# The second stage's decay products on TensorE: a plain 32-bit product, or two one-cycle passes on an exact high part and a rest

## The diff under test

GpSimd now multiplies `upto` by the rates' high part (rounded to the one-cycle format, F32R) and by the rest, in two instructions for each head, into two buffers that lie over `x`. TensorE adds up, for each of the two banks, a pass on the high and a pass on the rest, with a copy of `after` in that format as weights. VectorE makes that copy, the high part and the rest once, behind the copies of the rates out of the bank.

```diff
--- before.py
+++ after.py
@@ -1146,7 +1146,12 @@
         norm = s.sb("norm", [P, T])
 
         a_buf = x[:, 0:A_SLOTS, 0:NT * P].rearrange("p j (t i) -> p j t i", i=P)
-        b_early = Scope(nc, ctx, "prj", gap_at).sb("b_early", [P, BLK, BLK])
+        gap = Scope(nc, ctx, "prj", gap_at)
+        b_early = gap.sb("b_early", [P, BLK, BLK])
+        after_r = gap.sb("after_r", [P, P], F32R)
+        rate_hi, rate_lo = [gap.sb(n, [P, H, NT], F32R) for n in ("rate_hi", "rate_lo")]
+        x_r = Scope(nc, ctx, "prj", gap_at - 4 * KC * T).sb("x_r", [P, KC, T], F32R)
+        lu_hi, lu_lo = [x_r[:, j:j + A_SLOTS, 0:NT * P].rearrange("p j (t i) -> p j t i", i=P) for j in (0, A_SLOTS)]
         hp = s.sb("head_params", [2 * H, 2])
         na = s.sb("neg_rate", [2 * H, 1])
 
@@ -1166,6 +1171,7 @@
         lu_ready, dec_done, dec_read, kk_done, b_ready = [s.sem(n) for n in ("lu_ready", "dec_done", "dec_read", "kk_done", "b_ready")]
         b_stored = [s.sem(f"b_stored{p}") for p in range(A_SLOTS)]
         own_h, own_x, gc_ready = s.sem("own_h"), s.sem("own_x"), s.sem("gc_ready")
+        rate_split = s.sem("rate_split")
         block = s.block()
 
         def const(name, n=P):
@@ -1242,10 +1248,12 @@
                     if i == 0:
                         pool.wait_ge(own_x, 1)
                         pool.wait_ge(own_h, 1)
+                        pool.wait_ge(rate_split, 3)
                     if i >= A_SLOTS:
                         pool.wait_ge(b_stored[i % A_SLOTS], 32 * (i // A_SLOTS))
-                    pool.tensor_tensor(a_buf[:, i % A_SLOTS, :, :], const("upto").unsqueeze(1).broadcast_to([P, NT, P]),
-                                       per_token[:, 0, i, 0:NT].unsqueeze(2).broadcast_to([P, NT, P]), ALU.mult).then_inc(lu_ready, 1)
+                    for lu, rate in ((lu_hi, rate_hi), (lu_lo, rate_lo)):
+                        pool.tensor_tensor(lu[:, i % A_SLOTS, :, :], const("upto").unsqueeze(1).broadcast_to([P, NT, P]),
+                                           rate[:, i, :].bitcast(F32).unsqueeze(2).broadcast_to([P, NT, P]), ALU.mult).then_inc(lu_ready, 1)
             flow.substitute(pool, b_early[:, :, :], 0, range(BLK - 1))
             flow.substitute(pool, flow.b_late[:, :, :], 1, range(SUB_FIRST))
             pool.wait_ge(own_h, 1)
@@ -1271,13 +1279,15 @@
 
             def head_b(i):
 
-                pe.wait_ge(lu_ready, i + 1)
+                pe.wait_ge(lu_ready, 2 * (i + 1))
                 if i == 0:
                     pe.wait_ge(prep_act, 4)
                 else:
                     pe.wait_ge(dec_read, i)
                 for q, d_bank in enumerate((turned, decays)):
-                    mm = pe.matmul(d_bank[:, :], const("after"), a_buf[:, i % A_SLOTS, 4 * q:4 * q + 4, :].rearrange("p t i -> p (t i)"), start=True, stop=True)
+                    for lu in (lu_hi, lu_lo):
+                        mm = pe.matmul(d_bank[:, :], after_r[:, :], lu[:, i % A_SLOTS, 4 * q:4 * q + 4, :].rearrange("p t i -> p (t i)"),
+                                       start=lu is lu_hi, stop=lu is lu_lo)
                 mm.then_inc(dec_done, 1)
                 pe.wait_ge(k_ready, i + 1)
                 pe.wait_ge(sq_logged, min(i + 2, H))
@@ -1453,6 +1463,11 @@
                 dve.tensor_copy(per_token[:, r, :, 0:NT], by_head[:, part, 0:NT, r])
                 ins = dve.tensor_copy(per_token[0:TAIL, r, :, NT], by_head[0:TAIL, part, NT, r])
             ins.then_inc(prep, 1)
+            dve.wait_ge(prep, 2)
+            dve.tensor_copy(after_r[:, :], const("after")).then_inc(rate_split, 1)
+            dve.tensor_copy(rate_hi[:, :, :], per_token[:, 0, :, 0:NT]).then_inc(rate_split, 1)
+            dve.wait_ge(rate_split, 2)
+            dve.tensor_tensor(rate_lo[:, :, :], per_token[:, 0, :, 0:NT], rate_hi[:, :, :].bitcast(F32), ALU.subtract).then_inc(rate_split, 1)
 
             def unit_length(i):
                 dve.wait_ge(unit_ready, i + 1)
```

## What the kernel has to compute

```python
beta = jax.nn.sigmoid(b_raw.astype(f32))
log_a = -jnp.exp(a_log.astype(f32)) * jax.nn.softplus(a_raw.astype(f32) + dt_bias.astype(f32))
...
g = jnp.cumsum(log_a, axis=-1)
diff = g[..., :, None] - g[..., None, :]
dec_strict = jnp.exp(jnp.where(strict, diff, -jnp.inf))
a_kk = beta[..., :, None] * jnp.einsum('bnhid,bnhjd->bnhij', k, k) * dec_strict
```

## Baseline

| what | value |
|---|---|
| timed runs, median (three runs: 1470.63, 1471.83, 1553.3) | 1471.83 us |
| span of the profiled execution, slowest core | 1466.8 us |
| spans of the 8 cores | 1457.3 to 1466.8 us |
| busy over the span: TensorE matmul, VectorE, ScalarE, GpSimd | 96%, 52%, 32%, 31% |
| decay products (line 1280): records, mean | 32, 592 ns |
| their spread matrix on GpSimd (line 1247): instructions, busy from 740 to 962 us | 8, 15.7 us |

### Its profile

One profiled execution on the slowest core, in us unless ns is written; L12 is line 12 of the kernel. 1 busy time (PEld: TensorE's weight loads), 2 busy tenths in 40 slices (PEclk: granted clock), 3 DMA queues, 4 the chain that ended last, 5 costly groups with the idle time before them and its releaser, 6 DMA issues. The chain is left out here.

```text
span 1466.8 us, 25012 instructions; the slowest of 8 cores (1457.3 to 1466.8 us)
## 1 busy us (share of the span) xinstructions
PE 1408.7 (96%) x10120; PEld 1366.2 (93%) x10120; DVE 761.1 (52%) x1505; ACT 469.4 (32%) x834; POOL 450.6 (31%) x418
## 2 busy tenths in 40 slices
PE   3999999999999999999989999999899999999997
PEld 3999999999999999999979998999899988999997
DVE  7764454545354454535366677766576653231211
ACT  5423232231323222231356666511241225302001
POOL 1234433342534433342444222268440012000000
PEclk9999999999999999999999999999999999999999
DMA  6001110101101110101111222374866752389980
GB/s 208 16 29 58 56 60 29 58 29 58 58 29 58 58 58 29 58 29 59 44 62 42 72 88 88 103 199 161 243 191 167 219 148 85 126 268 332 333 276 16
DMA packets 95810, 157.89 MB, mean 108 GB/s; under 512 B 25424, under 2 KB 62672, under 8 KB 95696
## 3 DMA queue, kind: packets, MB, share of 16 engines
q1 hardware_dynamic: 95696, 156.28, 33.4%
HBM read 140.67 MB, written 15.59 MB: 107 GB/s over the span
## 5 line engine op out<-in xcount | busy, mean ns | idle before, releaser
L427 POOL TENSOR_TENSOR ffn_w_lo<-g_w_raw,ffn_w_hi 128x512 fp32r<-128x512 f32 x190 | 251.1, 1336 | 312.3 <-ACT ffn_w_hi L711 311.7
L613 PE MATMUL ffn_bank<-ffn_h,ffn_w_hi 128*128 128x352 f32 x976 | 316.6, 324 | 4.3 <-DVE ffn_h L861 2.0
L615 PE MATMUL ffn_bank<-ffn_h,ffn_w_lo 128*128 128x352 f32 x976 | 315.7, 323 | 0.0
L614 PE MATMUL ffn_bank<-ffn_h,ffn_w_hi 128*128 128x352 f32 x976 | 314.4, 322 | 0.0
L613 PEld LDWEIGHTS ffn_bank<-ffn_h,ffn_w_hi 128*128 128x128 f32 x976 | 183.9, 188 | 6.0 <-DVE ffn_h L861 2.5
L615 PEld LDWEIGHTS ffn_bank<-ffn_h,ffn_w_lo 128*128 128x128 f32 x976 | 185.5, 190 | 0.0
L614 PEld LDWEIGHTS ffn_bank<-ffn_h,ffn_w_hi 128*128 128x128 f32 x976 | 184.1, 189 | 0.2 <-issue 0.2
L711 ACT ACTIVATE ffn_w_hi<-g_w_raw 128x512 fp32r<-128x512 f32 x190 | 115.2, 627 | 210.0 <-PE ffn_bank L194 78.8
L192 PE MATMUL ffn_bank<-ffn_mid_hi,ffn_w_hi 128*128 128x352 f32 x528 | 171.2, 324 | 3.5 <-DVE ffn_mid_lo L936 1.9
L194 PE MATMUL ffn_bank<-ffn_mid_hi,ffn_w_lo 128*128 128x352 f32 x528 | 170.0, 322 | 0.0
L193 PE MATMUL ffn_bank<-ffn_mid_lo,ffn_w_hi 128*128 128x352 f32 x528 | 170.0, 322 | 0.0
(11 more groups left out here) (302 smaller groups left out, 2058.1 us busy)
## 6 DMA issues: line engine op xcount, KB each, us to landing
late_late_raw<-in_w_in SPq DMA_DIRECT2D x56, 512.0 KB, 4.3
g_w_raw<-in_ffn_w_gate SPq DMA_DIRECT2D x22, 512.0 KB, 4.3
g_w_raw<-in_ffn_w_down SPq DMA_DIRECT2D x22, 512.0 KB, 4.4
g_w_raw<-in_ffn_w_up SPq DMA_DIRECT2D x21, 512.0 KB, 3.9
g_w_raw<-in_w_in SPq DMA_DIRECT2D x17, 512.0 KB, 4.5
scratch_kv<-prj_out SPq DMA_DIRECT2D x16, 528.0 KB, 2.8
fin_w_ring<-in_ffn_w_gate SPq DMA_DIRECT2D x16, 512.0 KB, 18.9
fin_w_ring<-in_ffn_w_up SPq DMA_DIRECT2D x16, 512.0 KB, 19.2
```

The lines of the kernel that those rows point to most:

```text
L427: pool.tensor_tensor(self.lo[:, k, :, :], self.source(i, g, pair, name), self.hi[:, k, :, :].bitcast(F32), ALU.subtract).then_inc(self.lo_ ...
L613: pe.matmul(bank[k][:, 0:TH], w_hi, hi, start=first and kc == 0, stop=False, skip_group_check=True)
L614: pe.matmul(bank[k][:, 0:TH], w_hi, lo, start=False, stop=False, skip_group_check=True)
L615: mm = pe.matmul(bank[k][:, 0:TH], w_lo, hi, start=False, stop=kc == KC // 2 - 1, skip_group_check=True)
```

## Timing with the edit

New time over old: 1.0154, so slower.

| what | before | after |
|---|---|---|
| timed runs, median | 1471.23 us | 1493.1 us (four runs: 1491.71 to 1505.7) |
| ratio, 95% interval | | 1.0154 [1.0139, 1.0169] |
| span of the profiled execution, slowest core | 1466.8 us | 1489.9 us |
| spans of the six cores that kept their clock | | 1457.7 to 1464.9 us |

The prediction was 1466.3 us. The measured time is 22 us longer than before, not 5.5 us shorter. The ratio leaves out runs that are disturbed by over 1.5% above the fastest of their kernel.

What follows compares the result with a forecast made beforehand. The prediction took TensorE to bound the stretch where the change acts, busy for all 120 us. It summed 6.3 us saved less 0.8 us added to 5.5 us, giving 1466.3 us, with a range of 1463 to 1469.5.

Steps and rivals of the forecast that it cites:

- The step on TensorE: In each head's decay products, four one-cycle passes take 0.93 us instead of 1.72: 0.8 us less per head, 6.3 for eight.
- The step on VectorE: Behind the copy at 796.30, three short instructions and two waits, once, add 0.6 us, all on the path.
- The clock after the stall: After TensorE's idle time before its 797.23 us start, a longer stretch at the lower clock adds another 0.2 us.
- The rival that was named: In eight heads, GpSimd's second spread delays VectorE 1.93 us each, holding TensorE: 15.4 less 6.3 gives 1481 us; no separate chance.

## Review

### Why the prediction of 1466.3 us was wrong

**The main cause of the measured 1493 us is a pair of cores whose TensorE clock fell to 0.81 for 159 us.** In the profiled run of the changed kernel it struck cores 2 and 3 at 1298 us, when the last stage began; they ended at 1484.9 and 1489.9 us, and the six others at 1457.7 to 1464.9 us. A clock of 0.81 for 159 us takes 0.19 x 159 = 30 us of TensorE's work. All four first runs of the changed kernel had fallen cores, three of them a pair and one the four cores of a die. Of the kernel before three took 1468.77 to 1471.83 us, as runs without a fall do, and the fourth 1553.3 us. The prediction had no term for it and held that what TensorE saves "should move everything behind it".

**The fall isn't tied to the change's instructions.** The unchanged kernel, profiled again, had it in cores 6 and 7, with 1483.9 us against 1457.1 to 1468.0 us in the others. In 29 more runs of the kernel before on another chip 16 had fallen cores. The changed kernel timed again, with 14 runs against 23, gave a ratio of 1.0027 [0.9973, 1.0082]. So the first 1.0154 holds mostly which runs had a fallen pair. A kernel with plain products and the rest of the change kept fell in seven of 12 runs, too.

**Open:** whether the change makes a fall likelier. The changed kernel was free of it in 3 of 18 runs in all. On the chip that had 14 of these runs (3 free), the kernel before was free in 6 of 13 runs timed in the same way and in 15 of 23 more timed beside them. That leans towards more falls with the change, but 3 of 14 against 6 of 13 can be chance, and no run here shows a way in which the change would bring them about. On the other chip the changed kernel with its VectorE work moved was free in 4 of 12 runs, the one with plain products in 5 of 12, the kernel before with the VectorE work alone added in 3 of 13, and the kernel before as it was in 13 of 29. What picks the pair and the moment is not known either.

**The step on TensorE was right.** The four passes were put at 0.93 us in place of 1.72, or 0.8 us less for each of eight heads. They took 0.91 us. The time from the start of the first head's products to the start of the last's, averaged over the cores, went from 116.20 to 110.67 us: 0.79 us less for each of seven units. That lies on the path. With VectorE's three new instructions moved behind its reads of the bank that TensorE waits for, the cores that kept their clock (a mean granted clock of at least 0.985) ended at 1455.9 us on average instead of 1462.0, a gain of 6.1 us beside the 6.3 that were forecast.

**The step on VectorE was mis-sized.** The three instructions (a copy, a rounding and a subtraction, once) and their waits were put at 0.6 us, by the 0.15 us of a copy beside them, and the clock at another 0.2. The middle one alone took 2.33 us: it ended 0.05 us after GpSimd's subtraction, which the same semaphore had released and which had begun 0.1 us earlier. TensorE's wait grew from 1.31 to 4.18 us, and the cores that kept their clock lost 4.2 us in the kernel with all this work and the plain products. Rows before the change told of it (core 7): a copy of 3 elements a partition that took 0.15 us at 796.38 took 2.38 us at 833.87, under GpSimd's 2.53 us from 833.68.

```profile
796.38 0.15 DVE L1478 COPY prj_pre<-g_tables 128x3 f32<-128x3 f32 x1
...
833.87 2.38 DVE L1478 COPY prj_pre<-g_tables 128x3 f32<-128x3 f32 x1
```

```profile
833.68 2.53 POOL L1092 TENSOR_TENSOR prj_w_lo<-g_w_raw,prj_w_hi 128x1024 fp32r<-128x1024 f32 x1 [11.92 <-ACT prj_w_hi L1087]
```

That is what the Trainium skill's page "SBUF — State Buffer" says under "SBUF: two separate sides": VectorE, in its two-port modes or with two inputs in SBUF, and GpSimd share a pair of ports as a lock that one instruction holds to its end. The trace agrees, with 2.33 us for 64 elements ending 0.05 us after GpSimd.

**The clock after the stall was mis-sized as well.** The longer idle time is followed by a longer stretch at half clock. Before, core 0's TensorE restarts at 795.29 us and its clock is back at 1 from 798.7 us; after the change it restarts at 800.23 us, and the clock is back from 805.0. That is 1.4 us more of work at half clock, or 0.7 us lost in place of 0.2. With the 2.87 us of longer waiting it makes 3.6 of the 4.2 us; where the rest goes is not shown.

**Corrected sum:** 6.1 to 6.3 us won on TensorE less 4.2 us lost by VectorE is some 2 us. In the longer measurement the cores that kept their clock show it: 1460.1 us against 1462.6 and 1461.9 us of the kernel before on the same chip. Runs with no fallen pair took 1464.05 to 1467.44 us against 1465.98 to 1472.07. The predicted 1466.3 us and its range to 1469.5 would have held those three runs, in part by luck: 2 us off the 1471.83 us that the prediction started from is 1469.8. And 15 of the changed kernel's 18 runs had fallen cores. The range was too narrow for that: the 1553.3 us in the times before was the hint that this kernel's time has steps of far more than 3 us.

**The rival that was named didn't occur.** GpSimd's second spread was feared to hold VectorE up in each head, for 15.4 us. It costs nothing seen: with plain products and the second spread kept, the time from the first head's products to the last's was 116.19 us, beside 116.20 in the kernel before. The stall was of this kind, though: VectorE held up by GpSimd, once, in the unit where TensorE was already waiting.

### What to carry to other kernels

Look at the spans and clocks of the single cores, in several runs of each kernel, before a difference of one or two per cent on eight cores is given to a change: here one fallen pair costs 17 to 26 us, and the whole change was worth 2. Price a short VectorE instruction by what GpSimd does at that moment too, and not by its neighbours' durations alone; put new ones behind whatever TensorE waits for, above all where one semaphore releases both engines. With VectorE's three instructions moved there, the same idea gains 6.1 us instead of 2.

### What the runs showed of the hardware that was not expected

- A granted clock of 0.81 that strikes two neighbouring cores (2 and 3, 6 and 7, and so on) at one moment (within 0.3 us, each from its core's own start) and ends after 159.1 to 163 us. It came at 36 us, 772 us, 1289 us and 1298 us in the traces of three kernels. Each time one core of the pair had just taken up work after a wait of 1 us or more, at or near a stage's start, though most such starts pass without a fall. The other core fell with it wherever it was: at 1288.6 us one did so 8.6 us before its own wait at the start of the last stage ended. The Trainium skill's page "TensorE: Matmul & The Clock Gate" has a limit of current at 13/16 of the clock under "Part 1: The HAM clock gate", for a whole die once three of its cores run dense matmuls. The level of 0.81 agrees. The extent differs in these traces: a pair fell and not the die, and the eight cores ran at 1.00 for most of the span with TensorE busy throughout (96% of the span in the kernel before).
- Its price by where it strikes, as the mean excess of a pair over the cores that kept their clock: about 17 us for the fall at 36 us (1470.9 and 1474.5 us against 1455.9, the mean of that kernel), 21 us at 772 us, and 26 us at 1289 us and at 1298 us.
- Worse states are on the same chips: runs of up to 1670.04 us, in the unchanged kernel. In that run the four cores of one die had a mean granted clock of 0.805 to 0.809 and the other die 0.991 to 0.995, so a whole die can be at this level too, for the whole of a run.
